# A decoder layer on eight cores: first-phase weights in whole rows, row transposes by DMA, one centring on GpSimd, FFN loads held

## The diff under test

The `glu` weights come in four parts of 256 whole rows of the contraction instead of column blocks, and the first tile sums four banks together as the parts land. The rows of x go partly on GpSimd's queue, behind those weights and without waits. The subtiles 8 to 15 are transposed by DMA from buffers of their own, which lie where `w_uv` goes later, instead of by TensorE and VectorE. VectorE spreads all four blocks of convolution weights. GpSimd subtracts the mean in the LayerNorm of the first tile. The FFN's first load group waits until the third row transpose of attention has landed; the load of `gb3` is issued after the first two transposes of softmax weights; the first four FFN rows are scaled one per step.

```diff
+def rows1(k, g):
+    return k.hs1[g % 2] if g < 4 else k.hs1w[(g - 4) % 8]
...
 def early3(g):
 
-    return {NSUB - 5: (0,), NSUB - 4: (1, 2), NSUB - 3: (3,)}.get(g, ())
+    return (g + 6 - NSUB,) if NSUB - 6 <= g < NSUB - 2 else ()
...
+    k.hs1w = [tile("hs1w%d" % i, R1 + 2 * KB * i, [128, D], BF16) for i in range(8)]
...
 # sync_program
-    sp.wait_ge(k.ld_win["a0"], 16)
-    for g in range(4, 8):
-        rows(g)
-    sp.wait_ge(k.ld_win["a1"], 16)
-    for g in range(8, 12):
-        rows(g)
...
-    for g in range(12, NSUB):
-        rows(g)
+    rows(4)
+    rows(5)
+
+    sp.wait_ge(k.ld_win["q1"], 16)
+    rows(6)
+    rows(7)
+
+    for g in range(8, NSUB):
+        sp.wait_ge(k.hs.sem, k.hs.count(0, g))
+        sp.dma_start_transpose(out=k.hnT1[:, :, g * 128:(g + 1) * 128], in_=rows1(k, g)[:]).then_inc(k.tr_x[g - 8], 16)
...
-    for hf in range(2):
-        b, n = k.rb.find("B", 7, hf)
-        sp.wait_ge(b.full, n + 1)
-    sp.dma_start(out=k.gb3[:], in_=k.g_ffn_d.partition_broadcast(128)).then_inc(k.ld_gb3, 16)
     weights_transposed(0)
     for g in range(NSUB):
         if g + 1 < NSUB:
             weights_transposed(g + 1)
+        if g == 0:
+            for hf in range(2):
+                b, n = k.rb.find("B", 7, hf)
+                sp.wait_ge(b.full, n + 1)
+            sp.dma_start(out=k.gb3[:], in_=k.g_ffn_d.partition_broadcast(128)).then_inc(k.ld_gb3, 16)
...
 # pool_program
-    for nm, src, dst in (("g0", 512, 512), ("a0", 0, 0), ("g1", 768, 768), ("a1", 256, 256)):
-        pool.dma_start(out=k.w_glu[:, :, dst:dst + 256], in_=w_in_v[:, :, src:src + 256]).then_inc(k.ld_win[nm], 16)
+    for i in range(4):
+        pool.dma_start(out=k.w_glu[:, 2 * i:2 * i + 2, :], in_=w_in_v[:, 2 * i:2 * i + 2, 0:D]).then_inc(k.ld_win["q%d" % i], 16)
+    for g in range(8, 12):
+        rows(g)
+    pool.dma_start(out=k.tc[:], in_=k.tz_d[:, 0:2]).then_inc(k.ld_tz[0], 16)
+    pool.dma_start(out=k.xhalo[0:32, :], in_=k.xh_d).then_inc(k.ld_xh, 16)
+    for g in range(12, NSUB):
+        rows(g)
+    pool.dma_start(out=k.wst_f[:], in_=k.wst_d).then_inc(k.ld_wst, 16)
+    pool.dma_start(out=k.mask_f[:], in_=k.mask_d).then_inc(k.ld_mask, 16)
...
-    expand(pool, k, k.tbd_p, 0)
...
-    expand(pool, k, k.tbd_p, 1)
...
+    for i in range(8):
+        pool.wait_ge(k.tr_x[i], 16)
     pool.dma_start(out=k.w_uv[:], in_=w_in_v[:, :, 1024:2048]).then_inc(k.ld_win["uv"], 16)
...
     mixed(1)
+
+    pool.wait_ge(k.lmean.sem, k.lmean.count(0))
+    b, n = k.r1.find("u", 1, 3)
+    pool.wait_ge(b.full, n + 1)
+    for c in range(4):
+        i = pool.tensor_tensor(out=k.t1[c][:], in0=k.yT[:, c, 32:32 + 512], in1=k.lnm[0][:], op=ALU.subtract)
+        i.then_inc(k.subp.sem, k.subp.hit(c))
     conv_squares(2)
...
+    rows_landed(pool, k, 2)
     load_group(pool, k, 0)
...
 # pe_program
+    def glu_first():
+
+        four = []
+        for c in range(2):
+            for nm, c0 in (("g", 512), ("a", 0)):
+                b, n = k.r1.take("glu", 0, nm, c)
+                if n:
+                    pe.wait_ge(b.out, n)
+                four.append((b, c0 + c * 128))
+        for q in range(8):
+            if q == 6:
+
+                A1(1, 0)
+                A1(1, 1)
+            if q % 2 == 0:
+                pe.wait_ge(k.ld_win["q%d" % (q // 2)], 16)
+            for b, c0 in four:
+                i = pe.matmul(b.f32(), lhsT=k.w_glu[:, q, c0:c0 + 128], rhs=hn1(q, 0), start=(q == 0), stop=(q == 7))
+                if q == 7:
+                    i.then_inc(b.full, 1)
...
-            made(k.r1, "A1", 4 * t + s)
-        for c in range(4):
-
+            if t < 2:
+                made(k.r1, "A1", 4 * t + s)
+            else:
+                pe.wait_ge(k.tr_x[4 * t + s - 8], 16)
+        if t == 0:
+            glu_first()
+        for c in range(2 if t == 0 else 0, 4):
             glu_gate(t, c)
...
 # act_program: square1(g) and finish(...) for rows 0 to 7 in ones and twos, then
+    for g in range(8, 12):
+        square1(g)
+    finish(0, 8, 12)
+    for c in range(4):
+        sigmoid(1, c)
+        square1(12 + c)
+    finish(0, 12, 16)
...
 # dve_program
     for t in range(1, NT1):
...
+            if c < 2 and t + 1 < NT1:
+                scaled1(4 * t + 4 + 2 * c)
+                scaled1(4 * t + 5 + 2 * c)
...
+            if t == 1 and c == 3:
+                dve.wait_ge(k.ld_tz[0], 16)
+                dve.wait_ge(k.zero.sem, k.zero.count(0))
+                expand(0)
+            if t == 3 and c == 1:
+                dve.wait_ge(k.zero.sem, k.zero.count(1))
+                expand(1)
```

More of the change, by code:

```diff
@@ L157, in declare @@
     k.ld_xh, k.ld_wst, k.ld_mask = load("xh"), load("wst"), load("mask")
-    k.ld_win = {n: load("win_" + n) for n in ("a0", "a1", "g0", "g1", "uv")}
+    k.ld_win = {n: load("win_" + n) for n in ("q0", "q1", "q2", "q3", "uv")}
     k.ld_tz = [load("tz%d" % i) for i in range(2)]
@@ L170, in declare @@
     k.tr_P = [nc.alloc_semaphore("tr_P%d" % i) for i in range(2)]
+    k.tr_x = [nc.alloc_semaphore("tr_x%d" % i) for i in range(8)]
     def flag(name):
@@ L176, in declare @@
     k.ones, k.wsT, k.kc = flag("ones_made"), flag("wsT_made"), flag("kc_made")
-    k.zero, k.tbd_p, k.tbd_v = flag("toeplitz_zeroed"), flag("toeplitz_by_pool"), flag("toeplitz_by_dve")
+    k.zero, k.tbd = flag("toeplitz_zeroed"), flag("toeplitz_spread")
     k.stat, k.lnr, k.rstd = flag("sum_of_squares"), flag("log_mean_square"), flag("rstd_ready")
@@ L186, in declare @@
     k.sub, k.tt, k.app = flag("ln_centred"), flag("ln_scaled"), flag("ln_applied")
+    k.subp = flag("ln_centred_by_pool")
     k.mixg = flag("mix_gm")
@@ L226, in declare @@
     k.tc = tile("tc", R3, [128, 2, 32, 2, 32], BF16)
-    k.tbd = [tile("tbd%d" % i, R4 + 16 * KB * i, [128, 32, 2, 128], BF16) for i in range(2)]
+    k.tbd_t = [tile("tbd%d" % i, R4 + 16 * KB * i, [128, 32, 2, 128], BF16) for i in range(2)]
     k.xhalo = tile("xhalo", R4 + 16 * KB, [128, D], F32)
@@ L404, in load_group @@
                    in_=k.wd_d[c0 * 128:(c0 + G) * 128, :].rearrange("(g p) n -> p g n", p=128)).then_inc(k.ld_wd[gi], 16)
[L407 to L414, removed]
 def pool_program(pool, k):
@@ L419, in pool_program, with rows @@
     pool.dma_start(out=k.identb[:], in_=k.ident_d).then_inc(k.ld_ident, 16)
-    for nm, src, dst in (("g0", 512, 512), ("a0", 0, 0), ("g1", 768, 768), ("a1", 256, 256)):
-        pool.dma_start(out=k.w_glu[:, :, dst:dst + 256], in_=w_in_v[:, :, src:src + 256]).then_inc(k.ld_win[nm], 16)
-    pool.memset(k.tbd[0][:].rearrange("p r c t -> p (r c t)").bitcast(F32), 0.0).then_inc(k.zero.sem, k.zero.hit(0))
-    pool.memset(k.ones_b[:], 1.0).then_inc(k.ones.sem, k.ones.hit())
[L425 to L429, removed]
-    expand(pool, k, k.tbd_p, 0)
+    def rows(g):
+        pool.dma_start(out=k.h[:, g, :], in_=k.x_d[g * 128:(g + 1) * 128, :]).then_inc(k.ld_x[g], 16)
+    for i in range(4):
[8 more added lines that the diff above has]
+    pool.dma_start(out=k.mask_f[:], in_=k.mask_d).then_inc(k.ld_mask, 16)
+    pool.dma_start(out=k.kc_t[:], in_=k.bs_d).then_inc(k.ld_bs, 16)
+    pool.dma_start(out=k.bv[:], in_=k.bv_d.partition_broadcast(128)).then_inc(k.ld_bv, 16)
+    pool.memset(k.tbd_t[0][:].rearrange("p r c t -> p (r c t)").bitcast(F32), 0.0).then_inc(k.zero.sem, k.zero.hit(0))
+    pool.memset(k.ones_b[:], 1.0).then_inc(k.ones.sem, k.ones.hit())
     b, n = k.r1.find("halo")
@@ L434, in pool_program @@
     pool.wait_ge(k.wsT.sem, k.wsT.count())
-    pool.wait_ge(k.tbd_p.sem, k.tbd_p.count(0, 3))
-    pool.memset(k.tbd[1][:].rearrange("p r c t -> p (r c t)").bitcast(F32), 0.0).then_inc(k.zero.sem, k.zero.hit(1))
-    pool.wait_ge(k.zero.sem, k.zero.count(1))
-    expand(pool, k, k.tbd_p, 1)
-    pool.wait_ge(k.tbd_p.sem, k.tbd_p.count(1, 3))
+    pool.memset(k.tbd_t[1][:].rearrange("p r c t -> p (r c t)").bitcast(F32), 0.0).then_inc(k.zero.sem, k.zero.hit(1))
+    pool.wait_ge(k.tbd.sem, k.tbd.count(1, 3))
     pool.dma_start(out=k.tc[:], in_=k.tz_d[:, 2:4]).then_inc(k.ld_tz[1], 16)
+    for i in range(8):
+        pool.wait_ge(k.tr_x[i], 16)
     pool.dma_start(out=k.w_uv[:], in_=w_in_v[:, :, 1024:2048]).then_inc(k.ld_win["uv"], 16)
@@ L540, in A1 @@
         pe.wait_ge(k.hs.sem, k.hs.count(0, g))
-        transposes(k.r1, ("A1", g), rows(k.hs1[g % 2]))
+        transposes(k.r1, ("A1", g), rows(rows1(k, g)))
     def hn1(q, t):
         return k.hnT1[:, q, 512 * t:512 * (t + 1)]
+    def glu_first():
[16 more added lines that the diff above has]
+                    i.then_inc(b.full, 1)
     def glu_gate(t, c):
-        pe.wait_ge(k.ld_win["g%d" % (c // 2)], 16)
         b, n = k.r1.take("glu", t, "g", c)
@@ L551, in glu_value @@
     def glu_value(t, c):
-        pe.wait_ge(k.ld_win["a%d" % (c // 2)], 16)
         b, n = k.r1.take("glu", t, "a", c)
@@ L572, in pe_program @@
         for s in range(4):
-            made(k.r1, "A1", 4 * t + s)
-        for c in range(4):
+            if t < 2:
```

(113 more changed lines are left out.)

## The computation

```python
def reference(x, mem, ...):
    h = x
    mn = rmsnorm(mem, mem_norm_g)
    z = rmsnorm(h, norm_mix_g) @ w_in + b_in
    za, zg, zu, zv = jnp.split(z, [512, 1024, 1536], axis=-1)
    conv_out = silu(layernorm(causal_depthwise_conv(za * sigmoid(zg), conv_w, conv_b)))
    gm_out = gelu(zu) * (tril(w_s) @ layernorm(gelu(zv)) + b_s)     # in chunks of 128 positions
    h = h + concat([conv_out, gm_out]) @ w_out
    h = h + cross_attention(rmsnorm(h, norm_xa_g), mn, xa_wq, xa_wkv, xa_wo)   # 4 heads, 256 memory tokens
    h = h + (silu(hn @ w_gate) * (hn @ w_up)) @ w_down                         # hn = rmsnorm(h, norm_ffn_g)
    return rmsnorm(h, final_norm_g)
```

## Baseline

| | before |
|---|---|
| median of 3 runs | 897.87 us (895.63 to 959.75) |
| profiled execution | 894.99 us, span 893.6 us (slowest core; the cores lie between 889.0 and 893.6) |
| TensorE busy | 829.8 us (93%) |
| VectorE / ScalarE / GpSimd busy | 447.1 / 297.6 / 80.1 us |
| chain that ended last | PE 82%, DMA 9%, DVE 4% |
| granted TensorE clock, 45 to 65 us | 0.67 |

### Profiler output for the unedited kernel

How to read it: one execution, slowest core, us unless ns; L and a number is a source line. 1 busy time by engine, 2 the same in 40 slices (tenths; PEclk the granted TensorE clock), 3 DMA queues, 4 the chain that set the end, 5 groups by cost and what they waited for, 6 DMA issues and landing times.

```text
span 893.6 us, 12679 instructions; the slowest of 8 cores (889.0 to 893.6 us)
## 1 busy us (share of the span) xinstructions
PE 829.8 (93%) x4256; PEld 402.6 (45%) x4256; DVE 447.1 (50%) x680; ACT 297.6 (33%) x573; POOL 80.1 (9%) x72
## 2 busy tenths in 40 slices
PE   1768999997999789999999999999999999999995
PEld 1324495443448334444444444444444444444442
DVE  3358655689765467666643333333333333334457
ACT  2653125457784144443211111111111111114454
POOL 3036003234201000000010000100000100000000
PEclk9969967999999899999999999999999999999998
DMA  9970906002969974445579000290000830000124
GB/s 178 208 234 1 142 1 95 1 1 41 208 104 169 177 116 72 85 79 108 95 106 154 1 1 1 34 144 0 1 1 1 125 53 1 0 2 39 56 95 189
DMA packets 79294, 69.68 MB, mean 78 GB/s; under 512 B 52064, under 2 KB 64352, under 8 KB 78976
## 3 DMA queue, kind: packets, MB, share of 16 engines
q0 software_dynamic: 22032, 34.11, 25.8%
q1 hardware_dynamic: 57200, 34.76, 16.3%
HBM read 82.01 MB, written 8.39 MB: 101 GB/s over the span
## 4 chain that ended last, share of the span: by engine, by line
PE 82%; DMA 9%; DVE 4%; issue 2%; ACT 1%; POOL 1%; SPq 1%; DVEq 0%; ACTq 0%; POOLq 0%
PE psB L518 40%; PE psA L518 38%; DMA sb_w_glu<-w_in 3%; DMA sb_hnT<-sb_hs 3%; DMA sb_h<-x 2%; DMA sb_PT<-sb_P 1%; DVE sb_hs L1179 1%; PE psB L629 1%; PE psA L630 1%; PE psA L629 1%; PE psB L630 1%; ACT sb_junk L853 1%; ACT L858 0%; DVE sb_h L1392 0%; PE psA L656 0%
## 5 line engine op out<-in xcount | busy, mean ns | idle before, releaser
L1392 DVE TENSOR_TENSOR sb_h<-psB,sb_h 128x512 f32<-128x512 f32 x111 | 75.9, 690 | 64.2 <-PE psB L518 64.2
L853 ACT ACTIVATE sb_junk<-sb_h 128x1024 bf16<-128x1024 f32 x63 | 66.5, 1055 | 73.9 <-DVE sb_h L1392 60.2
L1524 DVE TENSOR_TENSOR sb_hmid<-psB,sb_sg 128x512 bf16<-128x512 f32 x44 | 30.4, 691 | 111.8 <-PE psB L518 108.3
L518 PE MATMUL psB<-sb_wd,sb_hmid 128*128 128x512 bf16 x357 | 85.2, 379 | 1.1 <-DVE sb_hmid L1524 1.1
L518 PE MATMUL psA<-sb_hnT,sb_wg 128*128 128x512 bf16 x360 | 85.0, 379 | 0.0
L1524 DVE TENSOR_TENSOR sb_hmid<-psA,sb_sg 128x512 bf16<-128x512 f32 x44 | 30.4, 692 | 109.0 <-PE psA L518 98.5
L1105 ACT ACTIVATE sb_sg<-psA 128x512 f32<-128x512 f32 x45 | 26.8, 597 | 172.3 <-PE psA L518 172.3
L1105 ACT ACTIVATE sb_sg<-psB 128x512 f32<-128x512 f32 x43 | 25.7, 597 | 172.6 <-PE psB L518 169.1
L518 PE MATMUL psA<-sb_hnT,sb_wu 128*128 128x512 bf16 x352 | 83.2, 379 | 0.0
L518 PE MATMUL psB<-sb_hnT,sb_wu 128*128 128x512 bf16 x352 | 83.2, 379 | 0.0
L518 PE MATMUL psA<-sb_wd,sb_hmid 128*128 128x512 bf16 x347 | 82.9, 379 | 0.0
(11 more groups left out here) (169 smaller groups left out, 1025.5 us busy)
## 6 DMA issues: line engine op xcount, KB each, us to landing
sb_h<-x SPq DMA_DIRECT2D x16, 512.0 KB, 12.1
out<-sb_yb SPq DMA_DIRECT2D x15, 512.0 KB, 2.7
sb_wg<-ffn_w_gate_up POOLq DMA_DIRECT2D x2, 1536.0 KB, 20.2
sb_wu<-ffn_w_gate_up POOLq DMA_DIRECT2D x2, 1536.0 KB, 30.1
sb_wd<-ffn_w_down POOLq DMA_DIRECT2D x2, 1536.0 KB, 37.3
sb_wg<-ffn_w_gate_up POOLq DMA_DIRECT2D x2, 1280.0 KB, 13.9
sb_wu<-ffn_w_gate_up POOLq DMA_DIRECT2D x2, 1280.0 KB, 21.7
sb_wd<-ffn_w_down POOLq DMA_DIRECT2D x2, 1280.0 KB, 27.4
```

The source lines that it names most:

```text
L518: i = pe.matmul(out, lhsT=l, rhs=r, start=(j == 0), stop=(j == m - 1))
L853: i = act.activation(out=junk[:], in_=k.h[:, g, :], func=AF.Square, accum_out=k.stat_t[:, si, g:g + 1])
L1392: i = dve.tensor_tensor(out=k.h[:, g, hf * 512:(hf + 1) * 512], in0=b.f32(), in1=k.h[:, g, hf * 512:(hf + 1) * 512], op=ALU.add)
L1524: dve.tensor_tensor(out=k.hmid[i % 2][:, c, :], in0=b.f32(), in1=k.sgb[m % 2][:], op=ALU.mult).then_inc(b.out, 1)
```

## On the chip

New time over old: 0.9892, so faster.

The changed kernel takes 886.51 us in the median, the kernel before 895.63 us beside it: ratio 0.9892, 95% interval 0.9872 to 0.9913. It is 1.1% faster, about 9 us, where 875 us and a gain of 22.5 us had been forecast. In some executions the cores of one die ran several per cent longer at a lower granted clock; the ratios leave these out. The profiled execution took 885.15 us; the span of its slowest core is 884.1 us, again core 2.

What follows compares the result with a forecast made beforehand. TensorE, busy for 93% of the span, was taken as the bound, with time won only where it stands still or runs at half clock. 13 + 2.5 + 7 = 22.5 us, so 898 becomes about 875 us, range 862 to 889.

Steps and rivals of the forecast that it cites:

- the first phase: Before the convolution: tile 1 without tile 2's rows, eight transposes off TensorE, tile 0 summed as weights land; 13 us won.
- the LayerNorm: Ahead of the first output projection: four subtractions moved to GpSimd take about 2.5 us out of VectorE's chain.
- attention: Holding FFN loads returns most of 5.9 us wait and 2.8 us low clock; held loads hit later transposes; net 7 us.
- The named danger: First phase: tile 2's row transposes take over 20 us beside loads, phase wins 3 us, about 887 us; within 2%: 0.33.

## Review

### Why the prediction was right in direction and wrong in size

The forecast was 875 us, 22.5 us faster: 13 us from the first phase, 2.5 us from the LayerNorm, 7 us from attention. The kernel came out 9 us faster, at 886.51 us against 895.63. In the mean of eight cores of one execution the three stages gave 6.7, 6.1 and -2.6 us, 10.1 together. The measured time lies in the stated range of 862 to 889 us, but not as it was summed up: two steps fell short and one gave more than was counted.

- **Attention is the step that failed, and the main cause of the missing gain.** The change holds the first FFN loads until the third row transpose of attention has landed. The forecast counted on the wait of 5.9 us for a row transpose and 2.8 us of low clock behind it, 8.7 us, and its net of 7 us left about 2 us for the held loads meeting later transposes. The 8.7 us did come back: the scores ran without a wait and at full rate. But the held loads, started at 286.22 us, then stood beside the first two softmax-weight transposes. These took 17.4 and 21.8 us until they had landed (3.3 us is the median), and TensorE waited 13.7 us for such transposes on the slowest core, where it had waited 5.2 us before, and lost 1.9 us more at a lowered clock. Attention grew from 151.0 to 153.6 us in the mean of the cores. With the hold alone taken out the kernel took 877.61 us, ratio 0.9784 instead of 0.9892, and attention 145.9 us; so the hold costs about 9 us, and without it the change would have been 2.2% faster. With the loads held until attention was over, in the same order of issue, the first two of these transposes landed in 3.06 us each, the waits for softmax weights fell to 0.6 us and attention up to its last product got 15.3 us shorter. So it is the loads beside the transposes, and neither the new order nor the transposes themselves.
- **Why the same collision costs more when it comes later.** Before the change the loads were issued at 272.01 us and TensorE had products of K and V to do, and its first scores, until 296.6 us; the second row transpose, the one the forecast calls the first, was 27.05 us in flight, beside the end of the load of `wo` and the FFN loads, and cost 5.9 us of waiting. With the hold the loads began at the start of the loop in which each step needs two transposes. From the issue of the first softmax-weight transpose at 291.02 us TensorE had work until 298.3 us, 7 us against 17.4 in flight, and behind it only one score product, 3.6 us, ahead of the second.
- **The first phase: right mechanism, size too large.** The forecast took 61 us from the start of tile 1 to the convolution on the slowest core, put 48 us in their place, which is nearly the rate at which the matmuls go, and counted the whole difference of 13 us: nothing was left for waits or for a lowered clock. Tile 1 did run without the rows of tile 2, and the transposes did leave TensorE, but the phase took 53.9 us on the slowest core and the gain was 6.7 us in the mean of the cores. Three amounts stand in the timeline after that the 48 us had no room for: the first 32 matmuls of tile 1 at a lowered clock (9.8 us instead of 6.9), the wait for the halo rows, which grew from 1.86 to 3.63 us, since VectorE makes them only after it has spread the convolution weights and scaled tile 3, and 32 matmuls at a lowered clock behind that wait (9.6 us instead of 6.9). Moving the spreading away took 1.3 us off the wait and shortened the stretch from tile 1 to the convolution to 49.3 us in the mean of the cores, against 51.3 to 52.9 in the runs without that move. No run undid the first phase by itself, so its 6.7 us rest on the traces.
- **Summing as the parts land brought nothing that the traces show.** The last weight part was waited for until 35.94 us, against 35.45 us for the last column block before, and tile 1 started at 50.66 us against 49.73 (48.9 against 49.3 in the mean of the cores). Only four of tile 0's eight banks were summed that way. Behind the last part the chain ran for 14.7 us more, through matmuls of tile 0, ScalarE's sigmoids and squares and VectorE's scaled rows. No run took this part out, so what the shape of the loads is worth stays open.
- **The LayerNorm: too small in the forecast.** 2.5 us were counted for four subtractions off VectorE. The wait ahead of the first output projection fell by 3.3 us (5.14 to 1.81), and with it went a fall of the clock, not in the forecast, that had stretched the first 8 matmuls to nearly twice their time, 1.6 us. With the centring put back the kernel took 892.06 us and the stage 5.7 us more.
- **The named danger did not come.** The new row transposes of the first phase were feared to take over 20 us beside the last loads, which would have ended near 887 us; that the time came out there is chance, since the reason was another. They landed in 3.2 us (median, 3.5 at most), and TensorE waited for none of them: the first was issued at 56.26 us, when the loads were ending (307 GB/s from 54 to 56 us, 175 from 56 to 58).

### What to carry to other kernels

A transfer that is held back is not gone: before holding it, look at what runs at the time at which it will then run, and how much other work the waiting engine has there. In this kernel the loads were better placed where the slow transfers were mostly hidden by independent work, even though that cost a wait of its own. And a wait on TensorE can cost more than itself: after 5.1 us of waiting, and after 3.6, the next 8 to 32 matmuls ran at up to twice their time, so look at the matmuls behind each wait.

### What the runs showed of the hardware

- A DMA transpose of 128 x 1024 in bf16 landed in 3.3 us in the median, and in 17.4 and 21.8 us beside loads of 1,536 KB each from another queue; the load of `wg` itself landed in 15.2 us. The Trainium skill, page "Trainium Kernel Development and Optimization", section "Key Constraints", says that transfers from all queues run on the same 16 DMA engines and interleave; the trace agrees, in that loads from GpSimd's queue slowed transposes from SyncE's. The Trainium skill, page "Advanced Engine Details and Errata", section "X-Bar Transpose (TRN2)", says that "TRN2 transpose DMAs are as fast as regular DMAs"; beside loads this does not hold here, since a transpose of 256 KB took longer than the load of 1,536 KB.
- The granted clock fell behind some waits and not behind others: in the changed kernel it was 0.50 from 81.5 to 85 us, behind the wait of 3.63 us, and 16 matmuls behind the wait of 10.35 us took 5.50 us instead of 3.6, while 16 behind a wait of 2.76 us ran at full rate. The length of the wait alone does not decide it: in the kernel before 16 matmuls ran at full rate behind a wait of 3.22 us, and with the spreading moved 8 took 3.5 us, twice their time, behind one of 2.27 us. At the first output projection the matmuls ran at full rate at once behind 1.81 us of waiting and at half rate behind 4.93.
